# VectorE takes the low parts of the second block's h, and TensorE closes the root's sum of squares in two products

## The edit

The subtraction that gives `h_lo` of the second block moves from GpSimd to VectorE. VectorE makes it for tile k-1 behind `hn` of tile k, and that of the last tile behind the loop. The addition of the last of the eight `sqg` tiles on VectorE goes: TensorE takes the sum of the first seven in one product and the last tile in a second one, into the same bank.

```diff
@@ gpsimd
-            for k in range(KD):
-                pool.wait_ge(sem("h_hi_ready"), 3 * KD + k + 1)
-                pool.tensor_sub(h_lo[:, k, :], hn[k % 4][:, :], h_hi[:, k, :]).then_inc(sem("h_ready"), 1)
             pool.wait_ge(sem("hidden_ready"), 1)
@@ tensor
             def big_norm(n):
                 if n == 3:
-                    pe.wait_ge(sem("sqg_added"), 7)
-                    pe.matmul(bank[4][:, :], ones, sqgsum[:, :], start=True, stop=True).then_inc(sem("gmm"), 1)
+                    pe.wait_ge(sem("sqg_added"), 6)
+                    pe.matmul(bank[4][:, :], ones, sqgsum[:, :], start=True, stop=False)
+                    pe.wait_ge(sem("nsqg"), KD)
+                    pe.matmul(bank[4][:, :], ones, sqg[(KD - 1) % 2][:, :], start=False, stop=True).then_inc(sem("gmm"), 1)
@@ vector, add_square
-                if n == 3:
+                if n == 3 and k < KD - 1:
                     dve.wait_ge(sem("nsqg"), k + 1)
                     done(dve.tensor_add(sqgsum[:, :], (sqg[0] if k == 1 else sqgsum)[:, :], sqg[k % 2][:, :]), "sqg_added")
@@ vector
             def final_norm():
 
+                def low3(k):
+                    dve.wait_ge(sem("h_hi_ready"), 3 * KD + k + 1)
+                    tick(dve.tensor_sub(h_lo[:, k, :], hn[k % 4][:, :], h_hi[:, k, :]), "h_ready")
                 dve.wait_ge(sem("token_std"), 1)
                 for k in range(KD):
                     if k >= 4:
                         dve.wait_ge(sem("h_ready"), 3 * KD + k - 3)
                     dve.wait_ge(sem("xg_ready"), k + 1)
                     tick(dve.scalar_tensor_tensor(hn[k % 4][:, :], std[:, :], col[:, G_MOD + k:G_MOD + k + 1], xg[:, k, :], ALU.mult, ALU.add), "hn_ready")
+                    if k:
+                        low3(k - 1)
+                low3(KD - 1)
                 weights_low()
```

## What the kernel has to compute

```python
def reference(x, ...):
    x = first_block(x, ...)          # ... + 0.5 * _swiglu(h, w_gate, w_up, w_down), then:
    #   return _rmsnorm(x, final_norm)
    return second_block(x, ...)

def _layer(x, c, ...):               # second block
    mod = jax.nn.silu(c) @ ada_w + ada_b
    shift, scale, gate = jnp.split(mod, 3, axis=-1)
    h = _rms_norm(x, norm_g) * (1.0 + scale[:, None, :]) + shift[:, None, :]
    proj = h @ w_in
    ...
    return x + gate[:, None, :] * out

def _rmsnorm(x, g):
    y = x * lax.rsqrt(jnp.mean(x * x, axis=-1, keepdims=True) + EPS)
    return y * g
```

## Where the time went without the edit

| what | value |
|---|---|
| time, median of 3 runs | 1823.74 us (1819.9 to 1824.51) |
| profiled execution | 1826.18 us, span 1824.4 us |
| TensorE busy | 1765.4 us (97%) |
| VectorE busy | 1030.8 us (57%) |
| ScalarE busy | 627.8 us (34%) |
| GpSimd busy | 86.0 us (5%) |
| chain that ended last | PE 91%; DVE 6%; POOL 2% |

### One profiled run, no edit

How to read it: one execution, slowest core, us unless ns; L and a number is a source line. 1 busy time by engine, 2 the same in 40 slices (tenths; PEclk the granted TensorE clock), 3 DMA queues, 4 the chain that set the end, 5 groups by cost and what they waited for, 6 DMA issues and landing times.

```text
span 1824.4 us, 22833 instructions
## 1 busy us (share of the span) xinstructions
PE 1765.4 (97%) x9171; PEld 1362.3 (75%) x9171; DVE 1030.8 (57%) x1645; ACT 627.8 (34%) x1047; POOL 86.0 (5%) x92
## 2 busy tenths in 40 slices
PE   7999999999988889999999999999999999999899
PEld 6888888887765557877888888888888666645677
DVE  5665444456566655437544457633544677756764
ACT  4221222231246761323322243312223566324631
POOL 0000000000012320000000000000000200011100
PEclk9999999899989999999999999999999999999999
DMA  6545332252200003212333233233332332201212
GB/s 215 182 165 187 113 108 76 64 186 94 70 1 1 2 1 115 82 58 70 93 101 106 93 99 92 86 94 110 94 100 80 89 101 94 86 23 36 73 59 89
DMA packets 232428, 163.60 MB, mean 90 GB/s; under 512 B 9372, under 2 KB 220548, under 8 KB 232196
## 3 DMA queue, kind: packets, MB, share of 16 engines
q1 hardware_dynamic: 230004, 157.95, 28.3%
q10 hardware_dynamic: 2320, 4.20, 0.6%
HBM read 155.84 MB, written 6.29 MB: 89 GB/s over the span
## 4 chain that ended last, share of the span: by engine, by line
PE 91%; DVE 6%; POOL 2%; issue 1%; SPq 0%; ACT 0%; DMA 0%; DVEq 0%
PE bank L962 24%; PE bank L964 24%; PE bank L963 24%; PE bank L1219 3%; PE bank L1207 2%; DVE bank L1974 2%; PE bank L1243 2%; PE bank L1386 1%; PE bank L1034 1%; PE bank L1041 1%; PE bank L1300 1%; PE bank L1516 1%; POOL Pm L521 1%; PE bank L1505 1%; PE bank L1174 1%
## 5 line engine op out<-in xcount | busy, mean ns | idle before, releaser
L962 PE MATMUL bank<-h_hi,w_hi 128*128 128x512 f32 x1200 | 478.9, 399 | 5.5 <-POOL h_lo L528 4.0
L964 PE MATMUL bank<-h_hi,w_lo 128*128 128x512 f32 x1200 | 467.5, 390 | 0.0
L963 PE MATMUL bank<-h_lo,w_hi 128*128 128x512 f32 x1200 | 467.5, 390 | 0.0
L582 ACT ACTIVATE w_hi<-w_raw 128x2048 fp32r<-128x2048 f32 (+3 forms) x134 | 236.8, 1767 | 525.2 <-PE bank L964 525.2
L1610 DVE TENSOR_TENSOR w_lo<-w_raw,w_hi 128x2048 fp32r<-128x2048 f32 (+3 forms) x134 | 283.4, 2115 | 56.9 <-ACT w_hi L582 54.5
L962 PEld LDWEIGHTS bank<-h_hi,w_hi 128*128 128x128 f32 x1200 | 225.3, 188 | 70.0 <-issue 17.7
L963 PEld LDWEIGHTS bank<-h_lo,w_hi 128*128 128x128 f32 x1200 | 225.3, 188 | 49.4 <-issue 4.1
L964 PEld LDWEIGHTS bank<-h_hi,w_lo 128*128 128x128 f32 x1200 | 225.2, 188 | 47.5
L962 PE MATMUL bank<-u_hi,w_hi 128*128 128x512 f32 x352 | 138.0, 392 | 0.0
L963 PE MATMUL bank<-u_lo,w_hi 128*128 128x512 f32 x352 | 137.9, 392 | 0.0
L964 PE MATMUL bank<-u_hi,w_lo 128*128 128x512 f32 x352 | 137.7, 391 | 0.0
(11 more groups left out here) (400 smaller groups left out, 2421.0 us busy)
## 6 DMA issues: line engine op xcount, KB each, us to landing
w_raw<-in_w_in SPq DMA_DIRECT2D x28, 1024.0 KB, 5.2
w_raw<-in_ffn_w_gate SPq DMA_DIRECT2D x44, 512.0 KB, 3.6
w_raw<-in_ffn_w_up SPq DMA_DIRECT2D x44, 512.0 KB, 4.8
w_raw<-in_ffn_w_down SPq DMA_DIRECT2D x32, 704.0 KB, 4.4
ada_w<-in_ada_w SPq DMA_DIRECT2D x16, 768.0 KB, 6.0
w_raw<-in_w_in SPq DMA_DIRECT2D x19, 512.0 KB, 4.0
w_raw<-in_w_out SPq DMA_DIRECT2D x8, 1024.0 KB, 5.0
w_raw<-in_w_branch_nsa SPq DMA_DIRECT2D x8, 512.0 KB, 5.1
```

The lines of the kernel that those rows point to most:

```text
L582: act.activation(w_hi[s % 2][:, 0:n], w_raw[s % 2][:, 0:n], ACT.Copy).then_inc(s_hi, 1)
L962: pe.matmul(o, l[0], r[0], start=first, stop=False)
L963: pe.matmul(o, l[0], r[1], start=False, stop=False)
L964: return pe.matmul(o, l[1], r[0], start=False, stop=last)
```

## Timing with the edit

The kernel needs nearly the same time, 0.33% less.

| | before | after |
|---|---|---|
| median | 1822.73 us (10 runs, 1817.98 to 1825.25) | 1815.84 us (10 runs, 1814.15 to 1821.37) |
| ratio, 95% interval | | 0.9967 [0.9956, 0.9978], that is 4.0 to 8.0 us less |
| profiled execution, span | 1824.4 us | 1813.3 us |
| TensorE, VectorE, GpSimd busy | 1765.4, 1030.8, 86.0 us | 1759.4, 1026.3, 70.4 us |
| mean granted clock of TensorE in the profiled execution | 0.990 | 0.994 |

The lines of the kernel after lie up to five off those of before: L528 is now L1664, the products L962 to L964 are L959 to L961, `w_lo` L1610 is L1609, `hn` L1668 is L1670. Two executions are best compared by distances from a common event. Here it is the start of VectorE's addition of the last x tile, right ahead of the hand-over: 1441.28 us in the trace before, 1436.47 us in the one after.

The account below looks back on a forecast made before the run. TensorE was taken as busy nearly throughout, waiting at the hand-over on GpSimd's subtractions: 3.2 us gained there, 0.9 us lost to a new wait, the root nothing, so 1823.7 - 2.3 = 1821.4 us, 8 in 10 between 1819.0 and 1824.3.

Parts of the forecast that it names:

- the hand-over between the blocks: Where TensorE waits for the second block's low parts of h: 3.2 us earlier, less a 0.9 us new wait, 2.3 us gained.
- when the kernel before finished its first two accumulators: Hand-over, kernel before: the last tile's products begin near 1461.1 and end near 1462.5; after the change near 1459.3, 3.2 us earlier.
- The mean of 1.69 us a tile: Hand-over, kernel before: GpSimd's eight subtractions take 13.51 us, about 1.69 us a tile, against 1.37 us of TensorE products.
- VectorE's 1.40 us a tile: Hand-over after the change: one hn (0.70 us) and one subtraction (0.69 us) on VectorE, against GpSimd's 1.69 us.
- the stated 1457.9: Time of the last low part on VectorE: first near 1448.3, seven more, and about 0.4 us for ScalarE's weight split.
- the forecast's 1460.2: Time the next slab's low weights are there: started at 1457.9 behind VectorE's last subtraction, 2.29 us instead of 3.38.
- TensorE's new wait: Behind the first two accumulators: TensorE waits for the next slab's low weights, losing 0.9 us of the 3.2 us.
- The first low part: Start of the hand-over: there near 1448.3 instead of 1449.3, as VectorE's 0.69 us replaces GpSimd's 1.7.
- ScalarE's weight split between its roundings: Among the eight low parts: ScalarE's weight split between the rounds adds about 0.4 us before the last low part.
- The feared pile-up: VectorE falls behind, each subtraction waiting 0.3 us more for ScalarE's rounding; takes the gain and 1.5 us more, 1825.2 us.
- the root's sum of squares in two products: Root: gives nothing, as it starts behind ScalarE's table load ending at 1445.15; two products end just below that.
- the starting point: Time of the kernel before that the forecast subtracted from: 1823.7 us in its sum.

## Review

### Why the prediction was wrong in size and right in place

The prediction put the whole effect at the hand-over between the blocks, where TensorE follows the low parts of h, and gave 2.3 us, 1821.4 us in all, with a range of 1819.0 to 1824.3 us. The kernel took 1815.84 us, 0.9967 [0.9956, 0.9978] of the time before. Direction and place were right. The size at the hand-over was half of what came there (2.3 against 4.4 to 4.6 us), 1815.84 lies below the range, and a gain of over 0.3% had been given a chance of 0.06 only; the measured one is 0.33%, with an interval from 0.22% to 0.44%.

**The main cause.** TensorE's first products of the second block follow the low parts of h, tile by tile. Before, GpSimd made the eight low parts 1.70 us apart and was held up further at the end, where one took 3.31 us. Now VectorE makes them 1.27 us apart, TensorE needs 1.39 us for the products of one, and so it runs on its own products as soon as the first is there: the first product comes 1.05 us earlier, and the eight tiles take 11.1 instead of 14.6 us. With the subtraction moved and nothing else changed, the next slab of weights was begun 18.22 us behind VectorE's addition of the last x tile instead of 22.77, as in the full change (18.21), and the kernel took 0.9970 [0.9957, 0.9982] of the time. Of the 4.56 us, 4.4 are left two slabs on.

**The step that failed: when the kernel before finished its first two accumulators.** The prediction took the 13.51 us of GpSimd in the chain of waits for all eight subtractions, and so the products that begin at 1461.1 us for those of the last tile, with an end near 1462.5. But the row of the chain counts x7. TensorE's rows, six products to a tile, show that the seventh tile began at 1461.12 and the eighth at 1462.62, and that the next slab followed at 1464.05. That is 1.5 us of the miss. The mean of 1.69 us a tile that was drawn from it (13.51 / 8; over seven it is 1.93) was near the 1.70 us of most, but it hid that one subtraction took 3.31 us. That one, the seventh, lay beside VectorE's subtraction for the next slab's low weights. When VectorE was made to wait until GpSimd had finished, the last two took 1.27 us each, the weights took 2.29 instead of 3.38 us, and the next slab started 1.4 us earlier. The prediction had read the 3.38 us as GpSimd's cost to VectorE and not asked what VectorE cost GpSimd.

**The term that was mis-sized: VectorE's 1.40 us a tile.** The forecast took a tile on VectorE as the sum of two durations, 0.70 and 0.69 us. The rows give 0.74 and 0.69 us, but instructions start before the one ahead is out of the record: `hn` at 1443.32, subtraction at 1443.98, next `hn` at 1444.58. From subtraction to subtraction it is 1.27 us. The sum built on it also does not come out as written: 1448.3 with seven more at 1.40 us and 0.4 us is 1458.5, and the stated 1457.9 is reached, to 0.1 us, only if the eighth is counted at 0.69 us, as no `hn` stands ahead of it in the code. Against the 1457.9 the last low part and the next slab's low weights came 0.7 and 0.8 us earlier (weights done at 1454.55, 18.08 us behind the x tile; the forecast's 1460.2 was 18.9), and TensorE's new wait for them, priced at 0.9 us, was under 0.1 us. TensorE itself had become as late: with 1.39 us of products against 1.27 us of low parts it is the slower of the two. Together the 1.5 and the 0.7 to 0.8 us turn 2.3 into the 4.6 us that the next slab's start shows.

**What held.** The first low part was forecast 1.0 us earlier, from the subtraction's 0.69 us in place of 1.7, and its products began 1.05 us earlier. For ScalarE's weight split between its roundings the forecast put 0.4 us: there was one wait of 0.49 us, which stretched one interval between low parts from 1.27 to 1.84 us. The feared pile-up, in which each subtraction waits for ScalarE, did not come: that 0.49 us was the only such wait. The forecast gave the root's sum of squares in two products nothing: alone they left the time at 0.9994 [0.9984, 1.0003], and the root began 3.89 us behind the x tile before and 3.90 us after, 0.02 us behind the end of ScalarE's table load both times.

**The rest of the distance.** From 1821.4 to 1815.84 us it is 5.6 us. Of these, 2.1 us are the hand-over (4.4 instead of 2.3). 1.0 us is the starting point: the forecast used 1823.74 us, and ten runs gave 1822.73. The ratio's 6.0 us is 1.6 us more than the 4.4 us, and the difference of the medians another 0.9 us more than the ratio's. These last are inside the interval, and the traces show a source: where not one instruction differs, the profiled execution after was already 4.8 us ahead, between 300 and 575 us, where TensorE's granted clock was 0.97 and 0.92 instead of 0.90 and 0.89. Where executions of both kernels at the same mean clock are most numerous, they differ by 4.5 and 4.7 us (thinner groups: 4.8 to 6.0). Across the hand-over itself three traces with the subtraction moved gained 4.38, 4.38 and 4.37 us on the trace before (by VectorE's weight subtractions, matched one by one), however far ahead they were by then (4.8, 0.3 and 6.2 us). What stays open is whether the change also shifts how often the chip grants the lower clock: 13 of the 22 executions of the changed kernel had a mean of 0.993 or more against 14 of the 35 of the kernel before, but with the subtraction alone it was 5 of 12, which speaks for chance without settling it. A range whose lower end lay at 1819.0 left no room for a clock that moves one kernel by 5 us from execution to execution.

**VectorE and GpSimd beside each other.** In turn with GpSimd's subtraction, `hn` took 1.77 instead of 0.75 us, and the subtraction 1.74 instead of 1.27 us. Where the weights' subtraction lay beside it, VectorE took 3.38 instead of 2.29 us and GpSimd 3.31 instead of 1.27 us. The Trainium skill, on the page "SBUF — State Buffer", section "SBUF: two separate sides", says that VectorE and GpSimd share a pair of ports which the instruction that starts first locks from start to end, also where a VectorE instruction with two inputs in SBUF meets a GpSimd one that reads SBUF. The rows agree nearly. With the weights, 2.29 and 1.27 us one behind the other would be 3.56 us, and GpSimd's seventh took 3.31 us. With `hn`, 0.75 and 1.27 us would make 2.0 us a tile, and the rows show 1.70 us. So the measurement decides: a pair takes some 0.3 us less than its two durations in turn. Whether the two overlap in part, or a record is longer than the lock, these rows don't tell. The Trainium skill, on the page "GPSIMD Engine Reference", section "Engine selection", advises VectorE for an elementwise operation, as GpSimd takes about twice as long with two inputs. Undisturbed, the rows here give 1.27 against 0.69 us, 1.8 times.

### What to carry to other kernels

Before a stretch of waits is priced, count the consumer's own rows in it (here products in sixes) to find which piece is the last; a chain row's count says how many pieces it holds, and the last can lie behind it. The pace of two instructions in turn is the distance from start to start, not the sum of their durations, and it is to be set beside the consumer's pace: a producer faster than that gains nothing more. Where a small operation leaves GpSimd, count also what VectorE's large operations beside it had cost it.

### What the runs showed of the hardware

- GpSimd's subtraction of 128x512 in f32 took 1.27 us with VectorE idle, about 1.74 us beside VectorE's `hn` (which then took 1.77 instead of 0.75 us), and 3.31 us beside VectorE's subtraction of 128x2048. That one took 2.29 us alone and 3.38 us beside GpSimd.
- VectorE's pair of 128x512 operations, 0.74 and 0.69 us long in the records, repeated every 1.27 us.
- At 39 us the kernel after was 0.3 us ahead of the trace before, and at 685 us 4.8 us, over the same instructions. When the hand-over began, the repeat of the same kernel was 6.2 us ahead of that trace, and the kernel with only the weights' place changed 3.0 us behind. So two single profiles differed here by up to 9 us ahead of any change, and the difference of their whole times doesn't show an effect of a few us. The distance from a common event to the next slab repeated to 0.02 us (18.21, 18.22 and 18.22; 22.77 and 22.79).
